# Attention tail among output groups, and conv parts in another order, in a decoder layer on eight cores

**Profiler page.** The page is one execution under the profiler, slowest core; times in us unless marked ns, Lnnn a source line. Parts: engine busy times, 40 slices in busy tenths (PEclk is TensorE's granted clock), DMA queues, the critical chain, the costliest instruction groups (busy, mean ns, idle before and its releaser), DMA issues.

```text
span 1544.5 us, 24767 instructions; the slowest of 8 cores (1534.5 to 1544.5 us)
## 1 busy us (share of the span) xinstructions
PE 1489.7 (96%) x9180; PEld 784.5 (51%) x9180; DVE 548.4 (36%) x1134; ACT 328.9 (21%) x751; POOL 94.5 (6%) x94
## 2 busy tenths in 40 slices
PE   6999989898999899999999999999999999999997
PEld 3544545554444466644456654446664445665443
DVE  5622677675574722221122221122222112222116
ACT  4623222221544521100011110001110001111222
POOL 0100000000000000000000000000000000000360
PEclk9999999999999999999999999999999999999999
DMA  9896475565845246537533453346433543364336
GB/s 300 170 130 65 82 107 101 99 118 132 261 86 87 33 71 132 106 55 145 84 56 55 74 91 55 55 63 93 64 55 62 92 65 56 57 93 71 55 55 245
DMA packets 112293, 149.61 MB, mean 97 GB/s; under 512 B 4273, under 2 KB 92081, under 8 KB 109777
## 3 DMA queue, kind: packets, MB, share of 16 engines
q0 software_dynamic: 92432, 91.85, 41.0%
q1 hardware_dynamic: 19474, 55.65, 11.5%
q10 hardware_dynamic: 272, 0.52, 0.1%
HBM read 215.61 MB, written 15.99 MB: 150 GB/s over the span
## 4 chain that ended last, share of the span: by engine, by line
PE 90%; DVE 3%; DMA 3%; issue 2%; SPq 2%; ACT 1%; DVEq 0%; ACTq 0%
PE pb L617 32%; PE pb L634 32%; PE pb L600 7%; PE pb L390 6%; PE pb L432 4%; PE pb L444 4%; DMA xs<-xin 2%; SPq L1323 1%; DMA MT<-UT 1%; PE pb L470 1%; PE pb L373 1%; PE sc L373 0%; PE sc L470 0%; PE pb L508 0%; PE sc L488 0%
## 5 line engine op out<-in xcount | busy, mean ns | idle before, releaser
L617 PE MATMUL pb<-xT,W 128*128 128x384 bf16 x3072 | 500.2, 326 | 0.2 <-issue 0.2
L634 PE MATMUL pb<-W,AT 128*128 128x512 bf16 x2304 | 497.9, 379 | 0.0
L617 PEld LDWEIGHTS pb<-xT,W 128*128 128x128 bf16 x3072 | 300.4, 98 | 198.9 <-issue 0.4
L634 PEld LDWEIGHTS pb<-W,AT 128*128 128x128 bf16 x2304 | 225.4, 98 | 271.4
L859 ACT ACTIVATE rtmp<-pb 128x384 f32<-128x384 f32 x192 | 94.5, 492 | 774.4 <-PE pb L617 774.4
L1227 DVE TENSOR_TENSOR AT<-rtmp 128x384 bf16<-128x384 f32 x192 | 107.2, 558 | 391.5 <-ACT rtmp L859 391.5
L1238 DVE TENSOR_TENSOR h<-h,pb 128x512 f32<-128x512 f32 x144 | 99.0, 688 | 379.0 <-PE pb L634 379.0
L390 PE MATMUL pb<-W,xT 128*128 128x512 bf16 x416 | 95.7, 384 | 0.0
L432 PE MATMUL pb<-xT,W 128*128 128x384 bf16 (+1 forms) x384 | 73.1, 347 | 0.9 <-ACT QT L742 0.9
L700 ACT ACTIVATE sqscr<-h 128x512 bf16<-128x512 f32 x72 | 45.5, 632 | 120.1 <-DVE h L1238 89.1
L444 PE MATMUL pb<-xT,W 128*128 128x384 bf16 (+1 forms) x384 | 68.2, 331 | 0.0
(11 more groups left out here) (147 smaller groups left out, 829.8 us busy)
## 6 DMA issues: line engine op xcount, KB each, us to landing
W<-w_up POOLq DMA_DIRECT2D x16, 2048.0 KB, 17.5
W<-w_down POOLq DMA_DIRECT2D x16, 2048.0 KB, 15.6
MT<-UT SPq DMA_DIRECT2D x128, 104.0 KB, 2.6
xs<-xin SPq DMA_DIRECT2D x10, 1024.0 KB, 9.5
W<-w_in POOLq DMA_DIRECT2D x8, 1024.0 KB, 20.1
W<-w_out POOLq DMA_DIRECT2D x4, 2048.0 KB, 16.4
y<-h SPq DMA_DIRECT2D x8, 1024.0 KB, 4.5
h<-xin SPq DMA_DIRECT2D x3, 2304.0 KB, 16.0
```

What stands on the lines that cost most here:

```text
L617: ins = e.matmul(PB[n % 4][:, 0:384], W[tile % 2][:, kc, fc * 128:(fc + 1) * 128], xT2[:, kc, tg * 384:(tg + 1) * 384], start=(kc == 0), s ...
L634: ins = e.matmul(PB[6 + k][:], AT[:, c, (b - 1) * 128:b * 128], W[tile % 2][:, c, :], start=(c == 0), stop=(c == 15))
```

**Old kernel.**

| | us |
|---|---|
| median of three runs | 1542.04 |
| the profiled execution | 1546.14 |
| its span, slowest core | 1544.5 |
| TensorE matmul busy in the span | 1489.7 (96%) |
| VectorE busy | 548.4 (36%) |
| ScalarE busy | 328.9 (21%) |
| TensorE busy, 150 to 200 us | 46.78 |
| TensorE busy, 250 to 300 us | 44.26 |
| TensorE busy, 340 to 380 us | 34.01 |
| TensorE busy, 380 to 420 us | 36.93 |
| share of the chain that ended last: PE / DVE / DMA | 90% / 3% / 3% |

**Reference program.**

```python
def mixer_inputs(h, g, w_in):
    xn = rms_norm(h, g)
    z = jnp.einsum('btd,dc->btc', xn, w_in)
    q, k, v, a, b = jnp.split(z, [...], axis=-1)
    u = a * jax.nn.sigmoid(b)
    return q, k, v, u
...
def conv_branch(u_hist, w_dw, b_dw, ln_g, ln_b):          # causal, depthwise, width 31
    y = lax.conv_general_dilated(u_hist, w_dw[:, None, :], (1,), 'VALID', ..., feature_group_count=CONV_CH)
    yf = (y + b_dw).astype(jnp.float32)
    mu = jnp.mean(yf, axis=-1, keepdims=True)
    var = jnp.mean(jnp.square(yf - mu), axis=-1, keepdims=True)
    yn = (yf - mu) * lax.rsqrt(var + LN_EPS) * ln_g + ln_b
    return jax.nn.silu(yn)
...
    h = h + concat(attn, conv) @ w_out
    h = h + relu(rms_norm(h) @ w_up)**2 @ w_down
```

**Patch.** The list of the middle stage holds one half step fewer behind each conv chunk; part 2 of a conv stands behind the second gate of the next chunk, ahead of parts 0 and 1. The halves left over at the end stand among the state transposes, the first eight attention output groups ("a") and the three conv parts of chunk 7. The loads of h's first column group are issued ahead of the MT of chunk 7. At the beginning, block 2 is evicted and multiplied ahead of block 3's transposes.

```diff
+        CP = (1, 2, 0)
...
             for tg in range(3):
                 MID.append(("g", c, tg))
                 half()
-                if tg == 2 and c > 0:
+                if tg == 1 and c > 0:
+                    MID.append(("c", c - 1, 2))
+                elif tg == 2 and c > 0:
                     MID.append(("c", c - 1, 0))
                     half()
                 MID.append(("v", c, tg))
@@
             if c > 0:
                 MID.append(("c", c - 1, 1))
                 half()
-                MID.append(("c", c - 1, 2))
-                if c == 7:
-                    MID.append(("s", 0, 0))
+            if 0 < c < 7:
                 half()
-                if c == 7:
-                    MID.append(("s", 1, 0))
-                half()
+        MID += [("s", 0, 0), ("s", 1, 0)]
+        half()
+        for fill in ("aa", "a", "a", "2a", "0", "a", "1", "a", "a"):
+            for f in fill:
+                MID.append(("a", sum(m[0] == "a" for m in MID), 0) if f == "a" else ("c", 7, int(f)))
+            half()
...
-        OUT = [(dg, b) for dg in range(4) for b in range(1, 10)]
+        OUT = [(0, b) for b in (1, 2, 3, 4, 5, 6, 7, 9, 8)] + [(dg, b) for dg in range(1, 4) for b in range(1, 10)]
...
-        OB = [(2, 3, 6, 7)[i % 4] if i < 36 else i % 4 for i in range(72)]
-        LN_PE = {5 + 2 * j: (j // 2, j % 2) for j in range(6)}
+        OB = [i % 3 if i < 8 else (2, 3, 6, 7)[i % 4] if i < 36 else i % 4 for i in range(72)]
+        OP = [max([j for j in range(i) if OB[j] == OB[i]] + [-1]) for i in range(72)]
+        LN_PE = {9 + 2 * j: (j // 2, j % 2) for j in range(6)}
@@ def pe_conv(e, c, g):
-            bank, dg = PB[(4, 5, 4)[g] if c == 7 else 3], diag[c % 2]
+            bank, dg = PB[3], diag[c % 2]
             e.wait_ge(s_diag, c + 1)
             e.wait_ge(d_m, 256 * (c + 1))
...
+            if 3 * c + CP[g] > 0:
+                e.wait_ge(s_y, 3 * c + CP[g])
@@ def pe_out(e, i):
-            if i == 0:
-                e.wait_ge(s_y, 21)
-                e.wait_ge(s_uop, 2)
+            if i < 2:
+                e.wait_ge(s_uos, i + 1)
+            elif i == 2:
+                e.wait_ge(s_uop, 1)
+            if i < 8:
+                e.wait_ge(s_at, 4 if b == 9 else 4 + 4 * b)
+            elif i == 8:
                 e.wait_ge(s_at, NU)
                 e.wait_ge(s_pe, NU)
-            elif i >= 4:
-                e.wait_ge(s_oh, i - 3)
+                e.wait_ge(s_y, 24)
+            if OP[i] >= 0:
+                e.wait_ge(s_oh, OP[i] + 1)
@@ def pe_program(e):
                 if i == 2:
                     pe_qkv_first(e)
+                elif i == 3:
+                    pe_qkv_proj(e, 2)
                 if i < 10:
                     pe_norm_tr(e, i, xnb_a[i % 3])
-                if 2 <= i - 1 < nq:
+                if 3 <= i - 1 < nq:
                     pe_qkv_proj(e, i - 1)
...
+                elif what == "a":
+                    pe_out(e, c)
-            for i in range(72):
+            for i in range(8, 72):
                 pe_out(e, i)
-                if i == 3:
-                    for g in range(3):
-                        pe_conv(e, 7, g)
@@ def dve_program(e):
-                elif 4 <= j <= 11:
+                elif j == 3:
+                    dve_norm_ev(e, 2, xT, 2)
+                elif 5 <= j <= 11:
                     dve_norm_ev(e, j - 2, xT, j - 2)
...
+                elif what == "a":
+                    dve_out(e, c)
@@ def sp_program(e):
             for c in range(8):
+                if c == 7:
+                    e.wait_ge(s_ga, 24)
+                    sp_h(e, 0, 1, 5, d_h[0])
+                    sp_h(e, 0, 5, 10, d_h[4])
                 sp_shift(e, c)
-            sp_h(e, 0, 1, 5, d_h[0])
-            sp_h(e, 0, 5, 10, d_h[4])
             sp_h(e, 1, 1, 10, d_h[1])
```

More of the change, by code:

```diff
@@ L335, in build_nc @@
         LB = [(0, 1), (4, 5), (0, 1)]
-        OUT = [(dg, b) for dg in range(4) for b in range(1, 10)]
+        OUT = [(0, b) for b in (1, 2, 3, 4, 5, 6, 7, 9, 8)] + [(dg, b) for dg in range(1, 4) for b in range(1, 10)]
         OUT += [(dg, b) for dg in range(2) for b in range(1, 10)] + [(dg, b) for b in range(1, 10) for dg in (2, 3)]
-        OB = [(2, 3, 6, 7)[i % 4] if i < 36 else i % 4 for i in range(72)]
-        LN_PE = {5 + 2 * j: (j // 2, j % 2) for j in range(6)}
-        LN_DVE = {9: [("v", 0, 0)], 12: [("v", 1, 0)], 16: [("v", 2, 0)]}
+        OB = [i % 3 if i < 8 else (2, 3, 6, 7)[i % 4] if i < 36 else i % 4 for i in range(72)]
+        OP = [max([j for j in range(i) if OB[j] == OB[i]] + [-1]) for i in range(72)]
+        LN_PE = {9 + 2 * j: (j // 2, j % 2) for j in range(6)}
+        LN_DVE = {13: [("v", 0, 0)], 16: [("v", 1, 0)], 20: [("v", 2, 0)]}
         for j in range(12):
-            LN_DVE.setdefault(9 + 2 * j, []).append(("c" if j < 6 else "s", (j % 6) // 2, j % 2))
+            LN_DVE.setdefault(13 + 2 * j, []).append(("c" if j < 6 else "s", (j % 6) // 2, j % 2))
         def dve_groups(n):
@@ L448, in pe_conv @@
         def pe_conv(e, c, g):
-            bank, dg = PB[(4, 5, 4)[g] if c == 7 else 3], diag[c % 2]
+            bank, dg = PB[3], diag[c % 2]
             e.wait_ge(s_diag, c + 1)
             e.wait_ge(d_m, 256 * (c + 1))
[L453 to L461, removed]
+            if 3 * c + CP[g] > 0:
+                e.wait_ge(s_y, 3 * c + CP[g])
+            else:
+                e.wait_ge(s_qe, nq)
+            if c == 7:
+                e.wait_ge(s_uop, 2)
             for m in range(8):
@@ L567, in pe_ln @@
             if tg == 0:
-                e.wait_ge(s_uos, 2)
+                e.wait_ge(s_oh, 8)
             elif tg == 1:
-                e.wait_ge(s_y, 24)
+                e.wait_ge(s_ex, NU)
             elif q == 0:
@@ L826, in act_program @@
                     act_exp(e, c)
[L827 to L830, removed]
+                elif what == "s" and c == 0:
+                    for half_ in range(2):
+                        e.wait_ge(s_uot, half_ + 1)
+                        e.activation(out=uo[:, half_ * 512:(half_ + 1) * 512], in_=PB[half_][:], func=AF.Copy,
+                                     scale=0.5).then_inc(s_uos, 1)
             act_ln(e, 0, 0)
@@ L996, in dve_y @@
         def dve_y(e, c, g):
-            bank, n = PB[(4, 5, 4)[g] if c == 7 else 3], 512 if g < 2 else 128
-            e.wait_ge(s_cm, 3 * c + g + 1)
-            if c == 0 and g == 0:
+            bank, n = PB[3], 512 if g < 2 else 128
+            e.wait_ge(s_cm, 3 * c + CP[g] + 1)
+            if c == 0 and g == 2:
                 e.wait_ge(d_kvo, 34 * 16)
                 e.wait_ge(s_qt, nq)
-            elif c == 4 and g == 0:
+            elif c == 4 and g == 2:
                 e.wait_ge(s_sc, 4)
@@ L1183, in dve_program @@
                     dve_step(e, what, c)
[L1184 to L1193, removed]
+                elif what == "s" and c == 1:
+                    for half_ in range(2):
+                        e.wait_ge(s_uot, 3 + half_)
+                        e.tensor_scalar(uop[:, half_ * 512:(half_ + 1) * 512], PB[2 + half_][0:32, :], 0.5, None,
+                                        op0=ALU.mult).then_inc(s_uop, 1)
+                elif what == "a":
+                    dve_out(e, c)
+            for i in range(8, 72):
                 dg, b = OUT[i]
```

**Effect.** New time over old: 1.0244, so slower.

| | before | after |
|---|---|---|
| median of four runs (lowest to highest), us | 1542.77 (1541.52 to 1825.85) | 1584.11 (1571.2 to 1596.97) |
| ratio, 95% interval | | 1.0244 (1.0177 to 1.031) |
| the profiled execution, us | 1546.14 | 1573.76 |
| its span, slowest core, us | 1544.5 | 1572.1 |

The kernel became slower.

The account below looks back on a forecast made before the run. TensorE was taken as the bound (96% busy), so only its waits and order count. Six chunks +10 us, tail +2, beginning -2.3, chunk 1 -1 gave +9 us: 1550 us, range 1539 to 1559, slower 0.65.

Parts of the forecast that it names:

- The middle stage: Gate and value products with conv parts: +10 us over six chunks, removed eviction waits included, and -1 us for chunk 1.
- a loop of 29 us per chunk: One-buffer MT loop: slot 11.5 us after load start plus about 15 us of TensorE work, 29 us where it was 27.4.
- waits of 7 to 8 us where one collides: Conv's wait for MT where a weight load collides with MT's load: 2.06 us becomes 7 to 8 us.
- no more eviction waits: Conv's third part waited for the second's eviction, 8.8 us in seven waits; spreading parts among gates removes nearly all.
- The tail: After the gates: fill hides 4 groups (7 us) and the cold conv, last MT queues behind h; +2 us with moved halves.
- The beginning: Block 3's transposes waited 3.7 us for input; multiplying block 2 there returns about 2.3 us, taken as -2.3 us.
- The sum: Whole kernel: +10 us over six chunks, tail +2, beginning -2.3, chunk 1 -1, given as +9 us.
- The way to the other side: Rival: MT lands within 11.5 us as TensorE's stalls delay the slot, eviction and tail waits vanish: 1531 us; faster 0.22.
- the 11.5 us: Middle stage: the first conv part's new slot comes about 11.5 us after MT's load starts; MT took 13.9 us without weights.

**Why the prediction was right in its direction and wrong in its size.**

The main cause: the change asks for MT, the shifted copy that the conv reads, too early. MT has one buffer. Its load starts when the previous chunk's last conv part ends and took 12 to 20.6 us, and the first conv part, moved from behind the third gate product to behind the second, is due about 11 us after that start (14.5 in one chunk). On the slowest core TensorE waited 22.1 us for MT among the gate and value products and ran them at a mean granted clock of 0.94, where it was 0.97 before. With the conv parts alone put back in their old places in TensorE's order the kernel took 1547.25 us, where the changed one took 1571 to 1574; with the new places kept and half of the load left out it took 1547.32 us.

By stage, on the means of the eight cores, the 25.3 us lost are 11.6 among the gate products, 10.7 in the tail (from the last gate product to the first output group that reads the conv) and 3.0 at the beginning.

- **The middle stage: right.** The prediction took a loop of 29 us per chunk without a weight load beside MT, waits of 7 to 8 us where one collides, no more eviction waits, and +10 us over six chunks, with 1 us less for the first. Measured were 27.5 to 30.9 us per chunk in the four without a collision, waits of 8.62 and 4.52 us at the two collisions, no eviction wait, and +11.6 us for the stage. But the sum nets two larger terms. Six attention halves leave the stage (with the parts put back it took 202.7 us, 11.7 less than before), and the new places of the conv parts add 23.3. The prediction had the waits of these places and not their clock: behind the three longest waits the granted clock was 0.50, the level of 1.2 GHz, and on the means of the cores 7.2 of the 23.3 us are busy time and 16.2 idle time. On the Trainium skill's page "TensorE: Matmul & The Clock Gate", the section "HAM oscillation — how this bites in real kernels" describes such waits for DMA that leave the next matmuls cold; here that is 4.87 us for a value product of 2.77.
- **The tail: the step that failed most.** The prediction took it as +2 us; it was +10.7. Among the causes of a late MT it named the 2.3 MB of h (the residual) that now stand ahead of the last MT, and left out the weight tile (4 MB by its shape) that is read at the same time. The tile was there before the change too: the last conv then started 18.3 us after the first issue of its load and waited 2.98 us. With h ahead as well it started 27.0 us after that issue and waited 15.3 us, since the output groups placed there to fill the time were done. With the tile alone held until MT had landed it was 15.3 us from issue to conv, the tail fell to 96.3 us, 0.6 over before and so under the +2 of the prediction, and the kernel to 1563.84 us. With h alone put behind MT nothing was won (1571.93 us): the wait of the conv became a wait of the fourth output group for h, 13.40 us.
- **The beginning: wrong in sign.** The prediction took back 2.3 us from a wait of 3.7 by multiplying block 2 of the input there, ahead of block 3's transposes; the stage became 3.0 us longer. The row it read was the wrong one (that wait is block 0's, at 13.87 us before, and it stayed); block 3's transposes waited 3.83 us for the eviction of block 2. Nor was the product free to start: it needs block 0's bank, which VectorE clears only behind its normalisation of block 3. TensorE waited 3.24 us there, ran the product in 6.39 us (5.48 before), and waited 1.73 us more at a later block. With the old order back, the stretch from the first products to the first gate fell from 113.8 to 111.2 us.
- **The sum.** 8.7 us too little for the tail, 5.3 for the beginning and 2.6 for the middle make 16.6 us of miss: 25.3 measured on the means against the 8.7 that its terms add up to. The slowest core, which sets the metric, lies further from the mean than before (spans 1557 to 1572 us, before 1534 to 1544), so that the 25.3 become 27.6 between the two longest spans; the median of 1584.11 us also takes in the two longest runs.
- **The way to the other side** (MT lands inside the 11.5 us, 1531 us) did not come: on the slowest core the quickest load took 12.0 us, and its conv still waited 1.12 us; beside a weight load it took up to 20.6.

What the change was worth without its two larger faults is shown by the run with the conv parts put back and the tile held: 1536.62 us, 0.47% under the kernel before (0.31 to 0.63%). The early product of block 2 is still in it.

**What to carry to other kernels.**

When a consumer of a buffer is moved earlier, first ask when the buffer can be refilled: with one buffer the loop is last reader, load, first reader, and the load has to fit between the two slots at its length beside whatever else is loading, not at its length alone. Add to a long wait in TensorE's work the slower clock behind it (0.50 for 3 to 4 us behind waits of 4.5 to 15.3 us here). Before placing work in a wait, list every transfer that is issued in it, on all queues: one that is needed much later can be held back for the one that is needed now. Here the held tile, issued at 402.63 us, was first read some 40 us later.

**What the runs showed that was not expected.**

- The order of two loads in one queue did not matter, a third on another queue did: with MT or h second the tail was 106.4 or 106.0 us, without the 4 MB tile beside them 96.3.
- Almost a third of the cost of the early conv parts was clock and not waiting: 7.2 of 23.3 us on the means of the cores, against the run with the parts put back.
- The work of six attention halves left the stage of the gate products, and TensorE's busy time there did not fall: 201.0 us before, 200.6 after, on the means of the cores.
